# Hybrid decoder layer on eight cores: norms turned by transposing transfers instead of TensorE, and scale and shift set by VectorE alone

**Profiler page.** The page is one execution under the profiler, slowest core; times in us unless marked ns, Lnnn a source line. Parts: engine busy times, 40 slices in busy tenths (PEclk is TensorE's granted clock), DMA queues, the critical chain, the costliest instruction groups (busy, mean ns, idle before and its releaser), DMA issues.

```text
span 3219.9 us, 51264 instructions; the slowest of 8 cores (3211.8 to 3219.9 us)
## 1 busy us (share of the span) xinstructions
PE 3120.8 (97%) x17924; PEld 1555.9 (48%) x17924; DVE 1474.5 (46%) x2238; ACT 1084.5 (34%) x1822; POOL 862.6 (27%) x798
## 2 busy tenths in 40 slices
PE   3999999999999999999999999999999999999999
PEld 2444444666644444444444444455566444444444
DVE  2334344677644442343343323458776444334233
ACT  4311035677641431110331110468765232301100
POOL 1433241113424352231130241010144244411310
PEclk8999999999999999999999999999999999999999
DMA  9543464221124662241560251231211355602511
GB/s 274 168 130 108 144 201 101 60 74 54 54 72 152 169 194 88 79 131 40 190 209 1 79 170 34 33 82 45 81 54 57 115 155 176 193 19 74 157 40 79
DMA packets 360543, 348.94 MB, mean 108 GB/s; under 512 B 76050, under 2 KB 332600, under 8 KB 360296
## 3 DMA queue, kind: packets, MB, share of 16 engines
q1 hardware_dynamic: 359584, 345.17, 35.6%
q10 hardware_dynamic: 712, 0.49, 0.1%
HBM read 312.05 MB, written 16.80 MB: 102 GB/s over the span
## 4 chain that ended last, share of the span: by engine, by line
PE 90%; ACT 3%; issue 2%; DMA 2%; DVE 2%; SPq 1%; POOL 1%; ACTq 0%; DVEq 0%; POOLq 0%
PE ps L922 89%; ACT tmp L1181 1%; DMA u<-tmp 1%; SPq L1744 1%; PE ps L987 1%; ACT L1181 1%; ACT half L1181 0%; DMA stg<-ffn_w 0%; DVE tmp L1367 0%; ACT u L1181 0%; DVE arena L1371 0%; DVE arena L1363 0%; POOL arena L1673 0%; DMA h<-x 0%; DMA tmp<-gla_gate_up 0%
## 5 line engine op out<-in xcount | busy, mean ns | idle before, releaser
L922 PE MATMUL ps<-u,wb 128*128 128x512 bf16 (+1 forms) x4480 | 1026.9, 380 | 11.3 <-DVE tmp L1371 4.4
L922 PE MATMUL ps<-u,arena 128*128 128x512 bf16 x4032 | 895.6, 380 | 11.7 <-ACT half L1181 4.9
L1181 ACT ACTIVATE half<-ps 128x512 bf16<-128x512 f32 x512 | 301.1, 595 | 1431.0 <-PE ps L922 1420.7
L922 PE MATMUL ps<-arena 128*128 128x512 bf16 (+4 forms) x3688 | 708.8, 347 | 6.9 <-DVE arena L1371 6.3
L922 PEld LDWEIGHTS ps<-u,wb 128*128 128x128 bf16 (+1 forms) x4480 | 428.1, 98 | 520.0 <-issue 28.3
L1363 DVE TENSOR_TENSOR arena<-ps,half 128x512 bf16<-128x512 f32 x352 | 243.3, 691 | 878.0 <-PE ps L922 862.0
L922 PEld LDWEIGHTS ps<-u,arena 128*128 128x128 bf16 x4032 | 393.4, 98 | 488.7 <-issue 22.9
L1363 DVE TENSOR_TENSOR h<-ps,h 128x512 f32<-128x512 f32 x576 | 398.1, 691 | 318.2 <-PE ps L922 317.9
L1685 POOL CAST wb<-stg 128x1024 bf16<-128x1024 f32 (+1 forms) x286 | 292.2, 1048 | 881.1 <-PE ps L922 742.7
L922 PEld LDWEIGHTS ps<-arena 128*128 128x128 bf16 (+1 forms) x3688 | 330.9, 100 | 369.1 <-issue 26.2
L1673 POOL TENSOR_TENSOR arena<-stg,gsh 128x512 bf16<-128x512 f32 x176 | 219.8, 1285 | 815.8 <-PE ps L922 783.0
(11 more groups left out here) (85 smaller groups left out, 1723.8 us busy)
## 6 DMA issues: line engine op xcount, KB each, us to landing
stg<-ffn_w SPq DMA_DIRECT2D x132, 1024.0 KB, 6.0
stg<-w_in SPq DMA_DIRECT2D x48, 1024.0 KB, 5.3
stg<-w_mod SPq DMA_DIRECT2D x28, 1024.0 KB, 6.6
stg<-w_in SPq DMA_DIRECT2D x52, 512.0 KB, 3.9
h<-x SPq DMA_DIRECT2D x32, 512.0 KB, 7.5
stg<-w_branch_gla SPq DMA_DIRECT2D x16, 1024.0 KB, 7.7
stg<-w_out SPq DMA_DIRECT2D x16, 1024.0 KB, 5.3
y<-h SPq DMA_DIRECT2D x32, 512.0 KB, 2.8
```

The costliest lines, as they stand in the source:

```text
L922: return eng.matmul(out=out, lhsT=lhsT, rhs=rhs, start=start, stop=stop)
L1181: return eng.activation(out=out, in_=in_, func=func, bias=bias, scale=scale, accum_out=accum_out)
```

**Timings so far.**

| | us |
|---|---|
| median of 3 runs | 3224.44 |
| lowest and highest run | 3222.53 and 3247.54 |
| the profiled execution, its own time | 3221.47 |
| its span, first to last instruction, slowest core | 3219.9 |
| spans of the 8 cores | 3211.8 to 3219.9 |
| granted TensorE clock, mean per core | 0.992 to 0.995 |

**Computes.**

```
u = rms_norm(h, g_ffn1) * (1 + sc1) + sh1
h = h + 0.5 * (1 + gt1) * (silu(u @ w1) * (u @ w3)) @ w2          # D 1024, hidden 2816
u = rms_norm(h, g_mix) * (1 + sc2) + sh2
h = h + (1 + gt2) * token_mixing(u)      # dilated window attention (12 heads, 3 dilations)
                                         # + chunked gated linear attention, merged, @ w_out
u = rms_norm(h, g_ffn2) * (1 + sc3) + sh3
h = h + 0.5 * (1 + gt3) * (silu(u @ w1') * (u @ w3')) @ w2'
```

**Modification.** All norms but that of the first feed-forward of the first sequence use the transposing DMA. Since l = 1 and 2 already did, this concerns one norm, `norm(0, 1, tt)`, whose 16 `turn` jobs (128 TensorE transposes) become 16 `tr` jobs on SyncE's queue. In the same five norms all four `uset` of a group go to VectorE, entered in the planner with 0.65 us each; the waits of TensorE for `u` (`uready`) follow. ScalarE's `uset` is left only for the first norm. The norm (0, 0) is unchanged.

```diff
             for t in range(tt - 3, tt + 1):
                 J("DVE", ("nmul", l, b, t), 0.85, [("nrr", l, b, g)], cls=1)
-                if l:
+                if l or b:
                     J("SP", ("tr", l, b, t), 1.3, [("nmul", l, b, t)], frees=[("xs", l, b, t)])
                 else:
                     J("PE", ("turn", l, b, t), 0.46, ...
             for i in range(4):
-                if l:
-                    J("DVE" if i % 2 else "ACT", ("uset", l, b, g, i), 0.65 if i % 2 else 1.42, [("tr", l, b, t) for t in range(tt - 3, tt + 1)] +
+                if l or b:
+                    J("DVE", ("uset", l, b, g, i), 0.65, [("tr", l, b, t) for t in range(tt - 3, tt + 1)] +
                       [("modA", l), ("modset", 12 * l + i)], cls=1)
...
-            xs=lambda l, b, tt: turned(l, b, tt) if l else ev["ps"]("turn", l, b, tt), bt=lambda *k: ev["ex"](*k),
+            xs=lambda l, b, tt: turned(l, b, tt) if l or b else ev["ps"]("turn", l, b, tt), bt=lambda *k: ev["ex"](*k),
...
             def uready(l, b, ts, parts=range(4)):
                 for i in parts:
-                    q.wait_ge(*(ev["uact"] if i % 2 == 0 else ev["udve"])(l, b, ts, i))
+                    q.wait_ge(*(ev["uact"] if i % 2 == 0 and not (l or b) else ev["udve"])(l, b, ts, i))
...
                 elif kind == "uset":          # VectorE
                     l, b, g, i = k
-                    if l:
+                    if l or b:
                         for tt in range(4 * g, 4 * g + 4):
                             q.wait_ge(*turned(l, b, tt))
...
-                        r = ts_(uv, uv if l else bank16("turn", l, b, g, i)[:, (dc % 2) * TS:(dc % 2 + 1) * TS],
+                        r = ts_(uv, uv if l or b else bank16("turn", l, b, g, i)[:, (dc % 2) * TS:(dc % 2 + 1) * TS],
                                 Amod[:, l, dc, b:b + 1], modT[:, l * 24 + dc, b:b + 1], ALU.mult, ALU.add)
```

More of the change, by code:

```diff
@@ L1233, in _ @@
                     l, b, g, i = k
-                    if l:
[L1235 to L1238, removed]
+                    q.wait_ge(*ev["ps"]("turn", l, b, 4 * g + 3))
                     q.wait_ge(*ev["modA"](l))
@@ L1241, in _ @@
                     for dc in (2 * i, 2 * i + 1):
-                        uv = u[:, dc, g * TS:(g + 1) * TS]
-                        r = act(uv, uv if l else bank16("turn", l, b, g, i)[:, (dc % 2) * TS:(dc % 2 + 1) * TS],
+                        r = act(u[:, dc, g * TS:(g + 1) * TS], bank16("turn", l, b, g, i)[:, (dc % 2) * TS:(dc % 2 + 1) * TS],
                                 AF.Identity, modT[:, l * 24 + dc, b:b + 1], Amod[:, l, dc, b:b + 1])
```

**After the run.** New time over old: 0.9932, so faster.

Over 20 runs the changed kernel took 0.9932 of the time before, 95% interval 0.9902 to 0.9961, that is -22 us, from -32 to -13; put against the 3224.4 of before it is 3202.5. The forecast was -12 and 3212 with a range of 3200 to 3229. In some executions, whatever the kernel, cores of one die show a lower granted clock than the others; such executions are left out of all ratios, and such cores (4 and 5 in the profiled execution of the changed kernel, at 0.81 from 100 to 200 us; 0 to 3 in that of e4) out of all medians over cores. So the rows of the changed kernel come from core 7, where nothing else is said; its span was 3194.5 us (core 7 before: 3219.9), and the six undisturbed cores took 3193.2 to 3199.3.

The account below looks back on a forecast made before the run. TensorE, busy 97% of the span, was taken as the bound, its work and stops all that counts. Terms -7.8 + 3.4 - 8 - 1.1 + 1.4 = -12.1, rounded -12, gave a 3212 us median, range 3200 to 3229.

Parts of the forecast that it names:

- the case that had half of the chances: The main forecast for the whole kernel: -12 us, from -8 to -17, chance 0.50.
- The 16 turns: Between the sequences, 128 transposes leave TensorE and all their time comes back: -7.8 us, bounds 7.2 to 7.8.
- the new waits: In the newly transferred norm, VectorE stands before `uset` for late transfers, holding up TensorE: +3.4 us, bounds 0 and 12.
- The rule on transpose paths: Skill's advice for the turns: TensorE 390 ns a block, transfer 1309; 118 us more for 16 tiles if all on path.
- The entrances: At both entrances into mixing, relieving ScalarE of `uset` cuts TensorE's idle time and clock loss: -8 us, bounds -11.7 and +2.
- Small `silu` waits: In the last rounds, waits for `silu` behind a ScalarE `uset` go away: -1.1 us.
- VectorE's longer uset: In 16 old groups, four more VectorE instructions before the next `g`, `hadd` or `qkn`, paid once: +1.4 us.
- GpSimd: VectorE's `uset` beside a busy GpSimd may slow down: nothing booked, bound 5.9 us for a group's eight.
- my signs of being wrong: 3 us gaps in most groups, transposes landing after 5 us, `uset` of 0.8 us beside GpSimd, or unchanged entrance idle time.
- Only the turns come back: Rival: at the entrances idle time stays or moves behind, leaving -4 us, 3220; chance 0.27 (-8 to 0).
- VectorE behind late transfers: Rival: in the 20 groups, late landings beyond 2.9 us plus the `uset` cost TensorE: +9 us, 3234; chance 0.11.
- The new plan: Rival: reordering in six attention stages costs up to +6, 3230, or gains as much, 3196; chances 0.07 worse, 0.05 better.

Follow-up runs that it names:

- e4: Kernel before, with all four `uset` of the mixing norm's last group on ScalarE, two more than before; 1.0007 of the time before.
- e1: Kernel before, with only the turn of norm (0,1) done by transposing transfers, ScalarE keeping its half of every `uset`; 0.997 of the time before.
- e3: Kernel before, with only the two ScalarE `uset` of the mixing norm's last group moved to VectorE; 0.9949 of the time before.
- e5: Changed kernel, with the `uset` of the norm before the second feed-forward shared between ScalarE and VectorE again; 0.9919 of the time before.
- e9: The changed kernel once more, nothing altered, for a second interval and profile; 0.9940 of the time before.
- e7: Changed kernel, with the planner told a transposing transfer takes 2.0 us of the queue in place of 1.3; 0.9992 of the time before.
- e8: Changed kernel, with the two `uset` of the mixing norm's last group given back to ScalarE; 0.9964 of the time before.
- e6: Changed kernel, with the planner told a transposing transfer takes 0.3 us of the queue in place of 1.3; 1.0066 of the time before.

**Why the prediction was right, and which size was off.**

The mechanisms named came about at the places named, but the time came out inside the range partly by luck. The measured -22 (and the -18 to -20 of the stretches and spans) lies beyond the case that had half of the chances (-8 to -17), and the forecast of -12 lies just outside the measured interval (-32 to -13). The whole of the entrances, 11.7, would only have made it 3208; the range went down to 3200 because half of a better plan was added, and no such gain occurred.

- *Bound and places.* Right: TensorE's work and its stops were all that counted, and the changes lie in the stretches named.
- *The 16 turns, -7.8, with the new waits, +3.4.* Net -4.4 was forecast, -6.1 (e1) to -6.9 (changed kernel) measured. All of the 7.8 came back; the new waits were over-sized: by difference 0.9 to 1.7 us, and 0.8 to 2.1 in the timelines. The first three groups met no late transfer; the fourth, amid weight loads, cost 1.32 us on one of six cores, where 1 was booked. Single transfers landed after 5 us or more (up to 8.3; 7.1 before), while the median stayed near 3. The two short waits behind the table load were not foreseen. Of the rows behind the price, the 0.52 at 2039 had been used in two terms: VectorE's `g` waited there 2.19 us for `silu` behind ScalarE's `uset`, after only 0.49 us for a transfer. That is worth 0.3 us in the sum. That `u` would still be early enough held: no TensorE wait names it there. I had taken the weight loads that slip behind the transfers as free; no wait for a cast appears there either.
- *The rule on transpose paths.* The Trainium skill ("VectorE: DVE Perf Modes", section on the three transpose paths) has TensorE the cheaper path where PSUM will do. e1 measures the opposite outcome for this kernel, -6.1 us with the longer path: the rows of eight blocks (0.447 us against 1.26 and 3.2) don't contradict its order of durations, but the cheaper one was paid on the only engine without idle time.
- *The entrances, -8.* The mechanism was right, the size was not: this is the mis-sized term. Measured -12.3 (-5.6 and -6.7), the upper bound of 11.7 and 0.6 more; e3 gives -12.4 with 8 instructions. I had capped the idle time at the 3.0 us per entrance that ScalarE is relieved of, 6.0 of 7.35, and then taken 2 of the 4.4 us of slow matmuls. So 1.35 us of the miss is the cap and 2.4 the clock. The cap fails since two things went at once, as far as the timelines show: the backlog in a chain that repeats at TensorE's own 1.94 us, and TensorE's direct wait for the `u` that ScalarE wrote last (2.30 us in the second sequence). The halving fails by the rows: with no stop the granted clock was 1.00 in these places, with stops of 3.35 and 4.0 us 0.53 and 0.66, and with 5.0 and 5.3 us (e4) 0.50 in both and 0.61 behind the second.
- *Small `silu` waits, -1.1, and VectorE's longer uset, +1.4.* Within a microsecond or two. The price showed up where I had not put it, +2.3 in the last merge (e5 takes it back), and the first feed-forward gained 1.4, less than its spread from core to core and between executions.
- *GpSimd.* I booked nothing, since a `uset` in place showed at most 0.462 us in the earlier trace rows. That was core 7; on core 6 of the same profile one took 1.12 us, on four others one took 0.70. In the changed kernel it reaches 1.37 us on core 7 (1.47 on core 6), so one of my signs of being wrong, `uset` of 0.8 us and more beside GpSimd, did appear, in 3 to 6 of 160 instructions per core (0 to 3 in e9); over the kernel its cost is inside the terms above. In e7 it appeared in 20 to 28, and cost 5.4 us for six instructions and 6.5 for eight (1646.68 to 1656.48 on core 3, in two parts), where my bound was 5.9 for eight. The Trainium skill ("SBUF — State Buffer", section on the two sides of SBUF) has the two engines take turns at one port pair. The traces agree: in all of them each `uset` in place of more than 0.48 us overlaps a GpSimd instruction. No run takes GpSimd's work away, so the cause is argued from this coincidence.
- *Rivals.* "Only the turns come back" falls with e3 and e8. "VectorE behind late transfers" did not occur in this form, but e6 makes it occur: +43 us against the changed kernel. "The new plan" moved nothing by more than 2.3 us; its better case, as much as -18 beyond the -12, would have been 3194 and not the 3196 given.

Sum: -4.4 became -6.9 and -8 became -12.3, together 6.8 us more than forecast, which with the small terms (-1.4 + 2.3 + 0.5, against +0.3) gives -18 against -12, by stretches.

**What to carry to other kernels.**

When one engine is busy all the time, price each step by the engine it stands on, not by its duration: the slower path wins if it uses idle hardware and its result is wanted late. Compare the period of a helper engine's chain with that of the bound engine; where they are equal, as here, a few small instructions in the chain cost their time, the wait for what they produce and the clock behind it, so bound the gain by all of what stands there, not by the work removed. In a kernel with an order fixed beforehand, the assumed latency of a transfer is worth as much as the transfer itself: 1 us too little per transfer cost 43 us here, and 0.7 too much cost 19. And look at all cores before calling a rare slow instruction absent: one plan had three of them per core, another over twenty.

**What the runs showed of the hardware that I had not expected.**

- TensorE stops of 3.35 and 4.0 us in all, split into four and three, none longer than 1.61 us at the first place and 2.30 at the second, went with a granted clock of 0.53 and 0.66 in the five microseconds at their end; stops of 5.0 and 5.3 us (e4) with 0.50 at both places; none with 1.00. Slow matmuls added 2.8 and 1.6 us to the idle time.
- Four transposing transfers, 5.3 us of SyncE's queue where no weight load was issued beside them (core 7 of the changed kernel, 1590.79), took 8.6 and 9.66 us beside weight loads, and the slowest landed after 8.3.
- A 128x512 bf16 `uset` on VectorE, 0.41 us, took up to 1.37 us next to GpSimd on core 7 of the changed kernel; in e7 six in a row took 7.44 us beside nine multiplications on GpSimd.
